# Half of a value projection moved between the first tiles of x, in an eight-core encoder block

## The chip, the cores and the metric

One Trainium2 chip; one program on its 8 cores, each with its own data and no traffic between them. The time is the device time, in microseconds (us), of the slowest core.

## The reference, cut to what matters

One encoder layer, applied to two requests of 512 tokens (64 columns by 8 rows), D_MODEL = 1024, head width 64, float32:

```
h = rms_norm(x) * norm_attn_g
proj = h @ w_in          # 512 qa | 128 ka | 128 va | 512 qb | 512 kb | 512 vb
group A: per-head rms_norm of qa, ka; rotary; attention of 8 heads over 512 keys
group B: attention of 8 heads over an 8 x 16 window of the grid, plus a bias
y = concat(rms_norm(ya), rms_norm(yb));  x = x + y @ w_out
x = x + relu(rms_norm(x) @ w_up)^2 @ w_down      # 1024 -> 4096 -> 1024
return rms_norm(x) * final_norm_g
```

## The kernel before, in words

Each core owns 128 tokens (16 grid columns by 8 rows) of one request; tokens are ordered so that its own tile is tile 0, the near columns of the window are tile 1, and tiles 2 and 3 are the rest. Queries are needed for tile 0, group B's keys and values for tiles 0 and 1, group A's keys and values for all four.

**Precision.** Every product is made of three TensorE (PE) passes. A weight piece of 128 rows lands in `w_raw`; ScalarE (ACT) rounds it into `w_hi` (the cast, line 855), VectorE (DVE) subtracts to give `w_lo` (line 1064); PE then multiplies hi by hi, hi by lo, lo by hi. `split(n)` on ACT and `split(n)` on DVE are these two steps for piece `n`. PE waits with `hi_split` for the cast and with `wait_piece(n)` for the low part.

**Pieces.** All weights stream through one numbered list, issued in that order by SyncE (SP), each engine handling it in the same order. Before the change the order for `w_in` is:

- pieces 0 to 7 (`IN_KV`): x, transposed, tile k (512 columns), with the 256 columns of `w_in` for group A's keys and values and the gain beside it, 384.5 KB; `x_hi` and `x_lo` are made from it (lines 869, 1078), 12 PE passes of 256 columns (line 556), and ACT squares x (line 863) for the mean square;
- pieces 8 to 11 (`IN_QA`): two k-steps of group A's queries each, 512 KB, 6 passes of 512 columns;
- pieces 12 to 19 (`IN_QK`): group B's queries and keys, one k-step each, 512 KB, 9 passes of 512 columns (lines 576, 580);
- pieces 20 to 23 (`IN_V`): group B's values, two k-steps each, 512 KB, 12 passes of 512 columns (`values_in(k)` is half a piece; lines 536 to 538);
- then `w_out` (`OUT`, 8 pieces), and 64 pieces of `w_up` and `w_down`.

`w_raw` has 13 slots, so piece n of 13 and above is loaded when piece n - 13 is used (`w_used`, counted up by PE piece by piece; `AFTER`); `w_hi` has 8 slots, so the cast of piece n waits for the use of piece n - 8. The slots of the x tiles are also held until x is squared (`x_sq_ready`, line 485). SP puts the tables after the fourth piece of `IN_QK`, `ident` after the eighth, and waits for `x_ms_ready` (line 511) before bias half 0, piece 22, bias half 1 and piece 23; the bias shares its memory with `x_sq`.

**Mean square.** DVE adds the eight squared tiles pairwise (`add_squares`, line 1074); PE sums over partitions with four matmuls against ones (line 595), after the first k-step of `IN_QK`; ACT takes the root (877), DVE the reciprocal (`rstd`, 1092). ACT then scales group A's projections out of PSUM into `pj` (883, 885), squares them (889, 890); DVE sums per head (1096), ACT takes the root (895), DVE the reciprocal (`hr`, 1099). DVE then scales the heads (1114, 1116), rotates keys (1121, 1125, 1142) and queries (1132, 1135, 1149). These DVE steps stand among `split` calls, by hand.

**Attention.** PE runs `values_in(0)` and `values_in(1)`, transposes group B's queries and keys (`turn`, 605), which ACT took out of PSUM first (`qkb`, 903), runs `values_in(2)` and `(3)`, then `scores(i)` for pairs of heads (0 to 3 group B, 4 to 7 group A; lines 619 to 623) with `values_in(4)` to `(7)` between them. For each head DVE adds the bias and takes the maximum (1190, or 1183 for group A), ACT takes the exponent (929, 933), PE transposes the probabilities (`turn_probs`, 637), ACT or DVE copies them back (`keep_turned`, 945, 1203), PE multiplies by the values (`values_b`, 649, `values_a`, 662). `values_b(0)` needs `vb`, which ACT and DVE take out of PSUM (973, 1237) when all eight `values_in` are done. Group A's queries and keys are transposed (`PREP_QA`, `PREP_KA`) once they are rotated. The order of all of this is written out by hand on each engine. Then come the output projection, and up and down products of the MLP, with PE as the engine that is always busy.

Of the kernel before, what the change touches and what calls it, by code (L numbers as in the profile page):

```python
# [58 lines left out]
IN_KV = 0  # L59
IN_QA = IN_KV + DT  # L60
QA_PIECES = DT // 2
IN_QK = IN_QA + QA_PIECES
IN_V = IN_QK + DT
V_PIECES = DT // 2
OUT = IN_V + V_PIECES
# [51 lines left out]
QB_BANK, KB_BANKS, STAT_BANK, VB_BANKS = 5, (3, 4), 6, (6, 7)  # L117
# [91 lines left out]
def encoder_program(nc, xkv_in, x_in, w_in, bias_c, final_gain, w_out, w_up, w_down, tables_c,  # L209
                    ident_c, y_out):  # L210
    with ExitStack() as ctx:
# [188 lines left out]
        def piece(n):  # L400

            if n < IN_QA:
                return xkv_in[n * P:(n + 1) * P, :]
# [3 lines left out]
            if n < IN_V:  # L407
                k = n - IN_QK
                return w_in[k * P:(k + 1) * P, A_COLS:A_COLS + QK_COLS]
            if n < OUT:  # L410
                k = 2 * (n - IN_V)
                return w_in[k * P:(k + 2) * P, A_COLS + QK_COLS:].rearrange("(k p) c -> p k c", p=P)
# [11 lines left out]
        def width(n):  # L424
            return KV if n < IN_QA else D
# [14 lines left out]
        def held(n, ring, late, early):  # L440
            if n < IN_QA:
                return ring[:, SLOT[n], SEQ:SEQ + KV]
# [9 lines left out]
        def x_raw(k):  # L452
            return w_raw[:, SLOT[IN_KV + k], 0:SEQ]

        def x_gain(k):
            return w_raw[:, SLOT[IN_KV + k], SEQ + KV:X_ROW]
# [23 lines left out]
        def _(sp):  # L480
            def load_piece(n):
# [3 lines left out]
                if n >= RAW_SLOTS and SLOT[n] < DT and landings(n) == 2:  # L485

                    sp.wait_ge(x_sq_ready, SLOT[n] + 1)
                dst, src = w_raw[:, SLOT[n], 0:X_ROW] if n < IN_QA else raw(n), piece(n)
# [4 lines left out]
            for n in range(IN_KV, IN_QA):  # L493
                load_piece(n)
# [5 lines left out]
            for n in range(IN_QK + 4, IN_V):  # L500
# [12 lines left out]
            load_piece(IN_V + 2)  # L513
            load_bias(1)
            load_piece(IN_V + 3)
# [17 lines left out]
        def _(pe):  # L533
# [14 lines left out]
            for _ in range(WARM_UP):  # L548
                nc.tensor.matmul(ps[STAT_BANK][:, 0:P], ones[:, :], ones[:, :], start=True, stop=True)
# [9 lines left out]

            for k in range(DT):  # L560
                n = IN_KV + k
# [7 lines left out]
                project_kv(k, x_hi, lo(n), False, k == DT - 1).then_inc(w_used, 1)  # L569

# [14 lines left out]
            for k in range(DT):  # L585
                mm = passes(IN_QA + k // 2, k, ((QA_BANK, 0, k % 2 * QA_COLS),), k == 0, k == DT - 1)
# [4 lines left out]
            for k in range(DT):  # L591
                if k == 1:
                    pe.wait_ge(x_sq_sum, 7)
                    for t in range(TILES):
                        mm = nc.tensor.matmul(ps[STAT_BANK][:, t:t + 1], x_sq[:, 0, tok(t)], ones[:, 0:1],
                                              start=True, stop=True)
                    mm.then_inc(x_ms_ready, 1)
# [70 lines left out]
            pe.wait_ge(x_rms_ready, 1)  # L668

            def values_in(k):  # L670
                n, cols = IN_V + k // 2, slice(k % 2 * V_COLS, (k % 2 + 1) * V_COLS)
                wait_piece(n)
                for t in range(2):
                    mm = three(ps[VB_BANKS[t]][:, :], x_hi[:, k, tok(t)], x_lo[:, k, tok(t)], hi(n)[:, cols],
                               lo(n)[:, cols], k == 0, k == DT - 1)
                if k % 2:
                    mm.then_inc(w_used, 1)

            values_in(0)
            values_in(1)  # L680
# [16 lines left out]
            turn_probs(0)  # L697
            values_in(6)
# [5 lines left out]
            turn_probs(1)  # L704
            values_in(7)

# [726 lines left out]
```

## Time and profile before

| | us |
|---|---|
| three runs | 194.82, 196.0, 217.12; median 196.0 |
| the profiled execution, its own time | 196.24 |
| its span, slowest core (core 0) | 194.5 |
| spans of all cores | 193.1 to 194.5 |
| busy, core 0: PE, DVE, ACT | 181.9, 152.8, 146.6 |

The span is from the first to the last instruction of core 0; 1.74 us of the execution's own time lie around it. PE counts as busy while its matmuls overlap, so a share of 94% is not 94% of its peak. The rows below are all of core 0.

### The profile page before, as it was taken

How to read it: one execution, taken by the hardware profiler on the slowest of the kernel's cores; microseconds unless marked ns; L12 is line 12 of the kernel's file. 1: busy time of each engine (PE TensorE's matmuls, PEld its weight loads, DVE VectorE, ACT ScalarE, POOL GpSimd, SP SyncE). 2: the span in 40 equal slices, each digit the busy share in tenths (PEclk: the TensorE clock that was granted, in tenths of full speed). 3: DMA queues.
4: the chain of work that ended last, by engine and by line, in shares of the span. 5: the costliest groups of instructions: out<-in, count | busy, mean ns of one | idle time of the engine just before them, and what ended most of it. 6: DMA issues, size and time to landing. Idle time of an engine off the chain costs nothing.

```text
span 194.5 us, 2737 instructions; the slowest of 8 cores (193.1 to 194.5 us)
## 1 busy us (share of the span) xinstructions
PE 181.9 (94%) x980; PEld 150.7 (78%) x980; DVE 152.8 (79%) x208; ACT 146.6 (75%) x231; POOL 12.3 (6%) x13
## 2 busy tenths in 40 slices
PE   7679689999999999999999999999999999999980
PEld 7679358778868788988687888888888888888880
DVE  0469694699793989718999999999969999599521
ACT  3778564987829896989369999998789777996112
POOL 0000001400000000067000000000000000000130
PEclk9999999999999999999999999999999999999997
DMA  5999999999999999307999999999999999991003
GB/s 134 265 314 251 324 333 282 339 284 312 332 342 301 297 305 410 143 0 175 309 270 336 340 292 334 321 349 329 295 322 322 372 319 320 325 350 53 0 3 108
DMA packets 16158, 52.56 MB, mean 270 GB/s; under 512 B 1680, under 2 KB 2064, under 8 KB 16144
## 3 DMA queue, kind: packets, MB, share of 16 engines
q1 hardware_dynamic: 16144, 52.38, 84.7%
q8 instruction: 8, 0.13, 0.3%
q14 instruction: 6, 0.05, 0.1%
HBM read 51.85 MB, written 0.52 MB: 269 GB/s over the span
## 4 chain that ended last, share of the span: by engine, by line
PE 69%; DVE 9%; DMA 8%; ACT 7%; issue 3%; SPq 2%; ACTq 0%; DVEq 0%
PE ps L536 18%; PE ps L538 17%; PE ps L537 17%; DMA w_raw<-w_in 8%; DVE w_lo L1064 5%; PE ps L576 5%; PE ps L662 3%; PE ps L580 3%; ACT w_hi L855 2%; SPq L491 2%; PE ps L792 2%; PE ps L637 2%; DVE x_sq L1074 1%; ACT probs L933 1%; PE ps L605 1%
## 5 line engine op out<-in xcount | busy, mean ns | idle before, releaser
L1064 DVE TENSOR_TENSOR w_lo<-w_raw,w_hi 128x1024 fp32r<-128x1024 f32 (+1 forms) x63 | 70.1, 1145 | 7.5 <-ACT w_hi L855 6.8
L855 ACT CAST w_hi<-w_raw 128x1024 fp32r<-128x1024 f32 (+1 forms) x66 | 62.2, 980 | 9.3 <-DMA w_raw<-w_in 5.6
L1064 DVE TENSOR_TENSOR late_lo<-late_raw,w_hi 128x1024 fp32r<-128x1024 f32 x24 | 28.0, 1222 | 4.3 <-ACT w_hi L855 4.2
L536 PE MATMUL ps<-w_hi,uT_hi 128*128 128x512 f32 (+1 forms) x72 | 26.7, 371 | 0.0
L538 PE MATMUL ps<-w_hi,uT_lo 128*128 128x512 f32 (+1 forms) x72 | 26.4, 367 | 0.0
L855 ACT CAST w_hi<-late_raw 128x1024 fp32r<-128x1024 f32 x24 | 24.2, 1056 | 2.4 <-PE ps L538 2.4
L536 PE MATMUL ps<-w_hi,x1T_hi 128*128 128x512 f32 x64 | 25.4, 397 | 0.0
L538 PE MATMUL ps<-w_hi,x1T_lo 128*128 128x512 f32 x64 | 25.0, 390 | 0.0
L537 PE MATMUL ps<-w_lo,x1T_hi 128*128 128x512 f32 x42 | 16.4, 390 | 0.0
L537 PE MATMUL ps<-late_lo,uT_hi 128*128 128x512 f32 (+1 forms) x44 | 15.9, 362 | 0.0
L538 PEld LDWEIGHTS ps<-w_hi,uT_lo 128*128 128x128 f32 x72 | 13.5, 188 | 2.4
L536 PEld LDWEIGHTS ps<-w_hi,uT_hi 128*128 128x128 f32 x72 | 13.5, 188 | 2.3
L536 PEld LDWEIGHTS ps<-w_hi,x1T_hi 128*128 128x128 f32 x64 | 12.0, 188 | 2.9 <-DVE w_lo L1064 0.3
L538 PEld LDWEIGHTS ps<-w_hi,x1T_lo 128*128 128x128 f32 x64 | 12.0, 188 | 2.6
L1078 DVE SCALAR_TENSOR_TENSOR x_lo<-w_raw,x_hi 128x512 fp32r<-128x512 f32 x8 | 6.0, 751 | 9.4 <-ACT x_hi L869 9.4
L580 PE MATMUL ps<-w_lo,x_hi 128*128 128x512 f32 x32 | 10.4, 406 | 1.4 <-DVE w_lo L1064 1.2
L576 PE MATMUL ps<-w_hi,x_hi 128*128 128x512 f32 x32 | 10.2, 401 | 1.2 <-ACT w_hi L855 1.1
L537 PE MATMUL ps<-w_lo,uT_hi 128*128 128x512 f32 (+1 forms) x28 | 10.5, 374 | 0.0
L1375 POOL TENSOR_TENSOR w_lo<-w_raw,w_hi 128x1024 fp32r<-128x1024 f32 x3 | 7.1, 2406 | 47.9 <-ACT w_hi L855 47.9
L576 PE MATMUL ps<-w_hi,x_lo 128*128 128x512 f32 x32 | 9.9, 392 | 0.0
L869 ACT ACTIVATE x_hi<-w_raw 128x512 fp32r<-128x512 f32 x8 | 5.7, 718 | 5.1 <-DMA w_raw<-xkv 5.1
L580 PEld LDWEIGHTS ps<-w_lo,x_hi 128*128 128x128 f32 x32 | 5.9, 188 | 4.4 <-DVE w_lo L1064 3.3
(147 smaller groups left out, 334.0 us busy)
## 6 DMA issues: line engine op xcount, KB each, us to landing
w_raw<-w_up SPq DMA_DIRECT2D x21, 512.0 KB, 16.2
late_raw<-w_down SPq DMA_DIRECT2D x19, 512.0 KB, 14.7
w_raw<-w_in SPq DMA_DIRECT2D x16, 512.0 KB, 16.9
w_raw<-w_down SPq DMA_DIRECT2D x13, 512.0 KB, 17.5
w_raw<-w_out SPq DMA_DIRECT2D x8, 512.0 KB, 17.8
w_raw<-xkv SPq DMA_DIRECT2D x8, 384.5 KB, 9.6
early_raw<-w_up SPq DMA_DIRECT2D x6, 512.0 KB, 12.8
late_raw<-w_up SPq DMA_DIRECT2D x5, 512.0 KB, 10.7
```

The source lines that it names most:

```text
L491: sp.dma_start(dst, src).then_inc(landed(n)[0], 16)
L536: nc.tensor.matmul(out, a_hi, b_hi, start=first, stop=False, skip_group_check=shared)
L537: nc.tensor.matmul(out, a_hi, b_lo, start=False, stop=False, skip_group_check=shared)
L538: return nc.tensor.matmul(out, a_lo, b_hi, start=False, stop=last, skip_group_check=shared)
L576: nc.tensor.matmul(ps[bank][:, :], x[:, k, tok(t)], hi(n)[:, c0:c0 + BANK], start=first and x is x_hi, stop=False)
L580: mm = nc.tensor.matmul(ps[bank][:, :], x_hi[:, k, tok(t)], lo(n)[:, c0:c0 + BANK], start=False, stop=last)
L662: mm = nc.tensor.matmul(ps[Y_BANKS[GRP_A]][:, h * HD:(h + 1) * HD], turned[:, b % T_SLOTS, tok(t)], pj_kv[:, v0:v0 + HD], start=(t == 0), ...
L855: nc.scalar.copy(hi(n), raw(n)).then_inc(hi_split, 1)
L869: nc.scalar.mul(x_hi[:, k, :], x_raw(k), x_gain(k)).then_inc(x_hi_ready, 1)
L1064: nc.vector.tensor_tensor(lo(n), raw(n), hi(n).bitcast(F32), ALU.subtract).then_inc(lo_dve, 1)
L1078: nc.vector.scalar_tensor_tensor(x_lo[:, k, :], x_raw(k), x_gain(k), x_hi[:, k, :].bitcast(F32), ALU.mult, ALU.subtract).then_inc(x_lo_rea ...
L1375: nc.gpsimd.tensor_tensor(lo(n), raw(n), hi(n).bitcast(F32), ALU.subtract).then_inc(lo_pool, 1)
```

## The change

The two first pieces of group B's values go to places 2 and 5 of the list, behind x tiles 1 and 3; `values_in(0)` to `(3)` run there on PE, and ACT and DVE split these pieces there. The x tiles take places 0, 1, 3, 4 and 6 to 9, `IN_QA` 10 to 13, `IN_QK` 14 to 21, and the two last value pieces 22 and 23, now one behind the other ahead of bias half 1. The matmuls of the mean square run in the middle of group A's queries (before k-step 4) instead of after the first k-step of `IN_QK`; they use bank 3 (`KB_BANKS[0]`), since bank 6 holds values, so PE's first k-step of `IN_QK` waits until ACT has read them. The scaling out of PSUM, the head norms and the rotary steps stand earlier by one or more splits on ACT and DVE, with both rotations ahead of the last two splits of `w_in`. In the attention, `values_in(4)` and `(5)` stand where `(0)` and `(1)` did, `(6)` after the transposes, `(7)` after `scores(1)`; nothing is left of them behind `scores(2)`. The transposes of group A come ahead of `turn_probs(0)`, `scores(3)` ahead of `turn_probs(1)`, and `vb`, `PREP_QA` and `PREP_KA` ahead of the copies on ACT and DVE. No computation and no transfer is added or removed.

```diff
-IN_KV = 0
-IN_QA = IN_KV + DT
+V_PIECES = DT // 2
+EARLY_V = 2
+KV_AT = (0, 1, 3, 4, 6, 7, 8, 9)
+V_AT = (2, 5, 22, 23)
+IN_QA = DT + EARLY_V
-STAT_BANK = 6
+STAT_BANK = KB_BANKS[0]
...
 SP:
-            load_piece(IN_V)
-            load_piece(IN_V + 1)
             sp.wait_ge(x_ms_ready, 1)
             load_bias(0)
-            load_piece(IN_V + 2)
+            load_piece(IN_QEND)
+            load_piece(IN_QEND + 1)
             load_bias(1)
-            load_piece(IN_V + 3)
...
 PE:
                 project_kv(k, x_hi, lo(n), False, k == DT - 1).then_inc(w_used, 1)
+                if k in (1, 3):
+                    values_in(k - 1)
+                    values_in(k)
...
             for k in range(DT):
+                if k == 4:
+                    pe.wait_ge(x_sq_sum, 7)
+                    for t in range(TILES):
+                        mm = nc.tensor.matmul(ps[STAT_BANK][:, t:t + 1], x_sq[:, 0, tok(t)], ones[:, 0:1],
+                                              start=True, stop=True)
+                    mm.then_inc(x_ms_ready, 1)
                 mm = passes(IN_QA + k // 2, k, ((QA_BANK, 0, k % 2 * QA_COLS),), k == 0, k == DT - 1)
             for k in range(DT):
-                if k == 1:
+                if k == 0:
+                    pe.wait_ge(x_rms_ready, 1)
...
-            pe.wait_ge(x_rms_ready, 1)
-            values_in(0)
-            values_in(1)
+            values_in(4)
+            values_in(5)
             (turn PREP_QB, PREP_KB0, PREP_KB1)
-            values_in(2)
-            values_in(3)
+            values_in(6)
             scores(0)
-            values_in(4)
             scores(1)
-            values_in(5)
+            values_in(7)
             scores(2)
-            turn_probs(0)
-            values_in(6)
             turn(PREP_QA); turn(PREP_KA)
-            turn_probs(1)
-            values_in(7)
+            turn_probs(0)
             scores(3)
+            turn_probs(1)
+            values_b(0)
             scores(4)
             turn_probs(2)
-            values_b(0)
...
 ACT:
                 if k:
                     square_x(k - 1)
+                if k in (1, 3):
+                    split(V_AT[k // 2])
...
-            splits(IN_QK + 5, IN_QK + 6)
-            splits(IN_QK + 6, IN_V + 2)
+            splits(IN_QK + 5, IN_QEND + 1)
             nc.scalar.activation(table_load[:, 1:2], eps[:, :], ACT.Exp)
-            act.wait_ge(w_used, IN_V)
+            act.wait_ge(w_used, IN_QEND)
             (qkb out of PSUM)
...
             exponents(0)
             exponents(1)
+            act.wait_ge(w_used, OUT)
+            nc.scalar.mul(vb[:, 0, :], ps[VB_BANKS[0]][:, :], rstd[:, 0:1]).then_inc(vb_ready, 1)
+            prep_high(PREP_QA, ...)
+            prep_high(PREP_KA, ...)
             keep_turned(0)
             exponents(2)
...
 DVE:
             scale_heads()
-            split(IN_V + 1)
+            split(IN_QK + 5)
             rotate_keys()
-            split(IN_V + 2)
+            split(IN_QK + 6)
             add_key_parts()
+            split(IN_QK + 7)
+            rotate_queries()
+            split(IN_QEND)
+            add_query_parts()
+            split(IN_QEND + 1)
             (prep_low of QB, KB0, KB1)
-            split(IN_V + 3)
-            rotate_queries()
-            add_query_parts()
```

## Rows read from the trace of the kernel before

**Rows 1.** The page's first line: span and instructions

```profile
span 194.5 us, 2737 instructions; the slowest of 8 cores (193.1 to 194.5 us)
```

**Rows 2.** Windows: stretch, length, busy per engine (instructions), PE clock, DMA share, GB/s

```profile
6.00:12.60 6.60, 4.98 (x36) 4.45 (x36) 3.25 (x7) 4.23 (x9) 0.00 (x0) 1.00 0.95 300
12.60:19.60 7.00, 6.96 (x57) 6.94 (x58) 6.60 (x13) 6.20 (x13) 0.00 (x0) 1.00 0.98 265
28.40:47.30 18.90, 18.82 (x85) 15.19 (x86) 14.41 (x16) 13.86 (x20) 2.69 (x2) 1.00 1.00 303
57.30:65.00 7.70, 7.70 (x53) 5.83 (x52) 4.75 (x17) 6.40 (x18) 0.00 (x0) 1.00 0.98 312
65.00:72.50 7.50, 7.50 (x63) 6.47 (x63) 6.96 (x11) 7.50 (x17) 0.00 (x0) 1.00 0.96 290
97.00:180.00 83.00, 83.00 (x382) 68.33 (x381) 77.96 (x80) 73.36 (x92) 0.00 (x0) 1.00 0.95 308
```

**Rows 3.** Timeline of ACT, opening: start, length, line, idle before and releaser

```profile
7.10 0.72 ACT L869 ACTIVATE x_hi<-w_raw 128x512 fp32r<-128x512 f32 x1 [1.22 <-DMA w_raw<-xkv]
...
11.48 0.72 ACT L869 ACTIVATE x_hi<-w_raw 128x512 fp32r<-128x512 f32 x1 [1.11 <-DMA w_raw<-xkv]
...
17.26 0.72 ACT L869 ACTIVATE x_hi<-w_raw 128x512 fp32r<-128x512 f32 x1
...
20.18 1.04 ACT L855 CAST w_hi<-w_raw 128x1024 fp32r<-128x1024 f32 x1 [1.38 <-DMA w_raw<-w_in]
...
25.27 1.05 ACT L855 CAST w_hi<-w_raw 128x1024 fp32r<-128x1024 f32 x1 [0.28 <-DMA w_raw<-w_in]
...
28.87 1.05 ACT L855 CAST w_hi<-w_raw 128x1024 fp32r<-128x1024 f32 x1 [1.32 <-DMA w_raw<-w_in]
```

**Rows 4.** Chain of work that ended last, 41 to 52: start, length, what

```profile
41.19 1.38 PE ps L576 x6
...
50.05 1.31 PE ps L605 x12
```

**Rows 5.** Timeline of ACT, 44 to 48

```profile
44.34 1.06 ACT L855 CAST w_hi<-w_raw 128x1024 fp32r<-128x1024 f32 x1 [1.18 <-DMA w_raw<-w_in]
45.42 1.28 ACT L899 ACT_TABLE_LOAD   x1
...
47.37 1.26 ACT L903 ACTIVATE qkb<-ps,rstd 128x512 f32<-128x512 f32 x2 [0.45 <-PE ps L580]
```

**Rows 6.** Timeline of the DMA queue's issues (SP), 32 to 34

```profile
32.84 0.95 SPq L491 DMA_DIRECT2D w_raw<-w_in  x1
```

**Rows 7.** DMA issues of that stretch: count, size, us to landing

```profile
w_raw<-w_in SPq DMA_DIRECT2D x1, 512.0 KB, 15.0
```

**Rows 8.** Timeline of DVE, 40 to 57

```profile
40.35 4.63 DVE L1064 TENSOR_TENSOR w_lo<-w_raw,w_hi 128x1024 fp32r<-128x1024 f32 x4
44.90 0.68 DVE L1114 TENSOR_TENSOR pj<-pj,hr 128x512 f32<-128x512 f32 x1
...
47.85 0.89 DVE L1125 TENSOR_TENSOR rt<-pj,tab_k 128x128 f32<-128x128 f32 x4
...
55.45 0.76 DVE L1135 TENSOR_TENSOR rt<-pj,tab_q 128x256 f32<-128x256 f32 x2
```

**Rows 9.** Timeline of all engines, 56.8 to 65

```profile
56.86 0.42 DVE L1190 CUSTOM_DVE_ANT_0 sB<-ps,biasm 128x256 f32<-128x256 f32 x1
...
57.32 0.51 ACT L929 ACTIVATE probs<-sB,negmax 128x256 f32<-128x256 f32 x1 [4.28 <-DVE negmax L1190]
...
58.33 0.19 PEld L619 LDWEIGHTS ps<-kbT_hi,qbT_hi 64*128 64x128 f32 x2 [0.37 <-issue]
...
59.00 0.42 DVE L1190 CUSTOM_DVE_ANT_0 sB<-ps,biasm 128x256 f32<-128x256 f32 x1 [0.68 <-PE ps L623]
...
64.96 0.51 ACT L929 ACTIVATE probs<-sB,negmax 128x256 f32<-128x256 f32 x1 [0.59 <-DVE negmax L1190]
```

**Rows 10.** Timeline of the DMA queue's issues (SP), 68 to 100

```profile
85.68 0.33 SPq L491 DMA_DIRECT2D w_raw<-w_up  x1
```

More of the change, by code:

```diff
@@ L491, in load_piece @@
                 sp.dma_start(dst, src).then_inc(landed(n)[0], 16)
-            for n in range(IN_KV, IN_QA):
+            for n in range(IN_QA):
                 load_piece(n)
@@ L499, in _ @@
             sp.dma_start(tables[:, :], tables_c).then_inc(tables_landed, 16)
-            for n in range(IN_QK + 4, IN_V):
+            for n in range(IN_QK + 4, IN_QEND):
                 load_piece(n)
             sp.dma_start(ident[:, :], ident_c).then_inc(ident_landed, 16)
-            load_piece(IN_V)
-            load_piece(IN_V + 1)
             def load_bias(i):
@@ L548, in _ @@
             for _ in range(WARM_UP):
[L549 removed]
+                nc.tensor.matmul(ps[KB_BANKS[0]][:, 0:P], ones[:, :], ones[:, :], start=True, stop=True)
             def project_kv(k, x, w, first, last):
@@ L558, in project_kv, with values_in @@
                 return mm
+            def values_in(k):
+                n, cols = V_AT[k // 2], slice(k % 2 * V_COLS, (k % 2 + 1) * V_COLS)
+                wait_piece(n)
+                for t in range(2):
+                    mm = three(ps[VB_BANKS[t]][:, :], x_hi[:, k, tok(t)], x_lo[:, k, tok(t)], hi(n)[:, cols],
+                               lo(n)[:, cols], k == 0, k == DT - 1)
+                if k % 2:
+                    mm.then_inc(w_used, 1)
             for k in range(DT):
-                n = IN_KV + k
+                n = KV_AT[k]
                 pe.wait_ge(x_hi_ready, k + 1)
@@ L597, in _ @@
                     mm.then_inc(x_ms_ready, 1)
+                mm = passes(IN_QA + k // 2, k, ((QA_BANK, 0, k % 2 * QA_COLS),), k == 0, k == DT - 1)
+                if k % 2:
+                    mm.then_inc(w_used, 1)
+            for k in range(DT):
+                if k == 0:
+                    pe.wait_ge(x_rms_ready, 1)
                 mm = passes(IN_QK + k, k, ((QB_BANK, 0, 0), (KB_BANKS[0], 0, BANK), (KB_BANKS[1], 1, BANK)), k == 0,
@@ L878, in _ @@
                                  scale=1.0 / D).then_inc(x_rms_ready, 1)
-            split(IN_QK + 2)
+            splits(IN_QA + 3, IN_QK + 2)
             act.wait_ge(rstd_ready, 1)
@@ L883, in _ @@
             nc.scalar.mul(pj_q, ps[QA_BANK][:, :], rstd[:, 0:1]).then_inc(pj_ready, 1)
+            split(IN_QK + 2)
             for t in range(TILES):
@@ L886, in _ @@
                               rstd[:, t:t + 1]).then_inc(pj_ready, 1)
-            split(IN_QK + 3)
             act.wait_ge(pj_ready, 1 + TILES)
@@ L891, in _ @@
                                  ACT.Square).then_inc(head_sq_ready, 1)
-            split(IN_QK + 4)
+            splits(IN_QK + 3, IN_QK + 5)
             act.wait_ge(hss_ready, 1)
```

92 lines of the change are left out of this document (38 added, 54 removed).

## The prediction

> **What bounds the kernel now.** All times are in us. I read the page first, then the windows, then the timelines of ACT, DVE and SP, with the chain of waits for what releases what. The span is 194.5 [rows 1]; the windows [rows 2] split it into regimes. From 97 to 180 PE is busy for 83.00 of 83.00: the MLP only follows whatever comes before it. In front of it the transfers are busy all the time (share 0.95 to 1.00). From 6.0 to 12.6 PE works 4.98 of 6.60, as it waits for tiles of x; from 12.6 to 19.6 it is full; after that the query pieces of group A set the pace (ACT idle for transfers 1.38 ahead of 20.18 and 1.32 ahead of 28.87 [rows 3]); from 28.4 to 47.3 it is full again (18.82 of 18.90). In the attention PE shows 7.70 of 7.70, but from 65.0 to 72.5 ACT is also at 7.50 of 7.50, and this ACT run starts with the exponent at 64.96 [rows 9]. So the time at which this exponent starts (unit 6) carries to the end. SP takes up the transfers of the MLP's weights, stopped by full buffers, at 85.68 [rows 10], released by PE; if all of that comes earlier together, nothing collides. I therefore follow the change up to the exponent of unit 6, and count the difference there as the gain.
>
> **Prices.** A pass of 512 columns takes 1.38 / 6 = 0.23 [rows 4], so a group B query/key piece (9 passes) 2.07, a value piece (12) 2.76, half of one 1.38, a k-step of group A's queries (3) 0.69. A pass of 256 columns takes 7.0 / 57 = 0.12 [rows 2], an x tile (12) 1.45. A cast on ACT is 1.05 long and the next starts after about 0.95 [rows 3, 5]. A low part on DVE is 4.63 / 4 = 1.15 [rows 8].
>
> **Part 1, the value pieces move forward.** Four pieces of the 512-column form land between 17.26 at the latest and 25.27 [rows 3]: 2.0 each. V0 follows the tile of 7.10, so it lands near 9.1, its cast ends at 10.1, its low part at 11.3; PE has finished two tiles by 9.7 and waits 1.6 (before, it also waited here). Tile 3 lands at 11.5 + 2.0 = 13.5, V1 at 15.5, cast to 16.5, low part to 17.6. PE: V0 11.3 to 14.1, two tiles to 17.0, waits 0.6, V1 17.7 to 20.4, four tiles to 26.2. Two value pieces are 5.5 of PE work; the tiles end 6.2 later than at about 20.0 before (PE was full up to 19.6). What is got back is the later idleness. Group A's queries land 4.0 later: 20.18 becomes 24.2, 25.27 becomes 29.3. The first low part is there at 26.3, just as PE is free; the second at 28.2 (0.2 lost), the mean-square matmuls take 0.8, the last low part is at 32.5, behind ACT's root, where PE waits 0.7. The group ends at 33.4.
>
> **Part 2, group B's queries and keys.** Their first lands at 30.5. From 28.87 to 44.34 [rows 3, 5] eight 512 KB pieces, the tables and the ident arrive, 8.9 pieces in 15.5, or 1.74 each. In the new order the same bytes stand ahead of the last of these pieces as stood ahead of V1, so it still lands at 44.3 and the others at about 32.5, 34.1, 35.8, 38.9 (tables between), 40.6 and 42.4. First piece on PE 33.4 to 35.5; each further one 2.07, with cast and low part ready by calculation within a few tenths of need (the fourth low part at 40.4 for a need at 41.1, the last at 48.6 for 49.3). PE ends at 35.5 + 7 x 2.07 = 50.0, against 47.33 before: 2.7 later, for 5.5 of work moved. Half of the moved work is absorbed. SP isn't late: it now waits for counts that PE reaches at 24.8 for the last piece, and for the mean square at about 29.9; before, this piece went out at 32.84 [rows 6], later than it will now, and the transfers stayed busy.
>
> **Part 3, the new edge at the third value piece.** Its transfer was issued at 32.84 and took 15.0 [rows 6, 7], so it lands at 47.84, and there the queue position is unchanged. The cast ends at 48.9. DVE: after the fourth low part at 40.4 one more low part (1.15), the head reciprocal (0.2), scaling 2 x 0.6, low part, rotation of keys 0.6 + 0.9, low part, sum 0.6, low part, rotation of queries 0.6 + 0.76, low part [rows 8]: 40.4 + 5 x 1.15 + 0.2 + 1.2 + 1.5 + 0.6 + 1.36 = 51.0. PE ends at 50.0 and waits 1.1 on DVE. Nobody on PE can pass, since the transposes are queued behind. Moving the rotation costs this wait and gains nothing alone: PE needs its results only behind `scores(2)`, which started at 58.33 [rows 9]. ACT, behind the cast, loads the exponent table (1.28 + 0.2 [rows 5]) to 50.4, once hidden before QK ended and now partly open, and takes `qkb` out by 52.2. PE needs it only at 51.1 + 2.76 = 53.9, so 1.7 of slack cover it. Transposes 1.31 [rows 4] to 55.2, `values_in(6)` to 56.6, `scores(0)` starts. In the trace the maximum starts 0.67 behind the start of the scores and the exponent 0.46 behind that [rows 9]: exponent 0 at 57.75, where it was at 57.32. Up to here the change costs 0.4.
>
> **Part 4, between exponent 0 and exponent 6.** Before, this took 64.96 - 57.32 = 7.64, and ACT was busy 6.40 of 7.70 [rows 2]; it waited since PE had `values_in(6)` and `(7)`, 2.76, in front of `scores(3)`. These are gone: `scores(2)` starts at about 59.2 (before 58.33), but `scores(3)` at 60.8 has only transposes ahead of it. ACT's work is the same set in another order, and can run through: at most 6.36 (6.40 less the 0.04 behind 64.96), at least about 5.9, as an instruction without a wait starts about 0.1 ahead of its forerunner's end, and four or five waits go. Exponent 6 then starts between 63.65 and 64.1, that is 0.9 to 1.3 sooner. I take 1.1. From there ACT's list is that of before, so the edge passes on to the MLP.
>
> **Bounds.** Costs that no row of before shows: the landing of V0 and V1 (per piece from 1.7, a third of 25.27 - 20.18, to 2.9, the step 17.26 to 20.18 [rows 3]; taken 2.0, the mean over all four); PE's wait at the third value piece (0 to 2.0, taken 1.1); the bank wait before the first group B piece (0 to 0.6, taken 0, as the root is read 3 us before). Together they give -0.8 to +1.5 around the sum.
>
> **The sum.** 196.24 - 1.1 = 195.1 for the profiled execution, whose span is 194.5; the median of the runs, 196.0, is 0.24 lower, so 194.9.
>
> **A rule against it.** The new waits for V0 and at the third value piece are 1.6 and 1.1. In rows of before the granted clock stays at 1.00 in a stretch where PE idles 1.6 of 6.6 [rows 2]. The Trainium skill (TensorE: Matmul & The Clock Gate, the part on the clock gate) says that the array's rate is released by activity and falls to half, 1.2 GHz, after idleness. By this rule the early waits could bring the clock down; rival D works out what that means from rows.
>
> **Rivals.**
> A, the opening hides more. If the value pieces land after 1.7 each and the small waits of 0.2 and 0.7 in group A's queries close, group B's part ends at 48.6. Then the landing at 47.84 binds: cast 48.9, low part 50.05, everything 1.0 sooner than in my sum: 193.9. For it: DVE and ACT have room early (3.25 and 4.23 of 6.60 [rows 2]). Against it: the mean pace of the four query pieces, and each low part that I count as just in time.
> B, all moved PE work is gained. PE reads as full from 28.4 to 72.5, so 5.5 fewer would give 190.5. Against it: the third value piece lands at 47.84 wherever PE is, so its low part is at 50.05 at the earliest, and ACT's run up to exponent 6 needs 5.9.
> C, the slower side: nothing is absorbed, as arrivals and PE work don't interleave. Group B's part ends at 47.33 + 5.5 = 52.9 instead of 50.0; PE's wait of 1.1 is covered, so all is 1.8 later than in my sum: 0.7 slower than before, 196.7. It decides from an end at 52.2. For it: PE already has no idle time between 12.6 and 19.6, and each transfer behind V0 is 2 to 4 later. Against it: ACT's idleness for transfers between 19 and 29 [rows 3], which PE had to share.
> D, the clock falls to 1.2 GHz at V0's wait and stays there through V0, tiles 2 and 3, and V1: 8.4 of passes take 16.8, and with some 2 of idleness to absorb it the time is about 6 longer, 201. For it only the rule; against it the clock of 1.00 across the same kind of waits.
> E, that the change doesn't do what it says (no early work at all) is excluded by the code; a gain of nothing by equal terms lies within my own range.
>
> **How the numbers follow.** Chances: forecast 0.52 (own range 194.0 to 195.9), A 0.22, B 0.06, C 0.16, D 0.04. Two per cent of 196.0 is 3.9, which is about what a measurement can tell from no change. Faster by over that: B and a little of A, 0.07. Slower by over that: D and a tail of C, 0.05. Within: 0.88. The range 192.4 to 197.2 holds the forecast, A with its bounds and C with its bounds, and leaves out B and D.
>
> **What would show it.** Right: casts of V0 and V1 at about 9.1 and 15.5; group A's first cast at about 24.2; the last group B passes ending at about 50; PE idle for about 1 ahead of `values_in(4)`, released by DVE; exponent 0 near 57.7 and exponent 6 near 63.9; PE full from there to 180. Wrong: group B's part ending before 48.5 or after 52; the exponent of unit 6 sooner, but the output projection not; transfers late in the MLP, with PE waiting for low parts there; a granted clock under 1.00 before 30.

## The result, and the profile after

The kernel became slower by a small amount: median 196.75 us against 195.36 us for the kernel before on the same chip (8 runs each), a ratio of 1.0081, 95% interval [1.0061, 1.0101]. The forecast was 194.9; 196.75 lies inside its range, on the other side of no change. The 194.9 was worked out below the 196.0 of the three runs then known; below 195.36 the same gain of 1.1 gives 194.3. In some executions (1 of 62 of the kernel before, one chip at about 0.9 left out, 1 of 8 of the changed one, from none to all of those of a version below) pairs of cores ran at a granted clock of 0.81 from about 15 us on, with spans of 209 and more: the ratios leave such executions out and don't speak of how often they occur, and the cores outside this state are called undisturbed.

The page of the profiled execution (own time 196.83 us, of which I show the span, busy times and granted clock in 40 slices) first:

```profile
span 195.0 us, 2737 instructions; the slowest of 8 cores (192.1 to 195.0 us)
PE 182.5 (94%) x980; PEld 152.6 (78%) x980; DVE 153.3 (79%) x208; ACT 146.2 (75%) x231; POOL 13.3 (7%) x13
PEclk9988999999999999999999999999999999999998
```

The slowest core is now core 2; in [rows 1] the page stood for core 0. The busy times hardly differ, but the third and fourth slice of PEclk, 9.75 to 19.5 us, show an 8. The view by core shows that the eight cores no longer agree:

```profile
core 0: 193.3 us, clock 0.996
core 1: 192.1 us, clock 0.991
core 2: 195.0 us, clock 0.989
core 3: 194.8 us, clock 0.987
core 4: 194.6 us, clock 0.988
core 5: 192.2 us, clock 0.994
core 6: 192.9 us, clock 0.994
core 7: 194.7 us, clock 0.987
```

Before, all lay between 193.1 and 194.5. Now cores 0, 1, 5 and 6 are at 192.1 to 193.3, each 0.9 to 1.2 faster than it was, and cores 2, 3, 4 and 7 at 194.6 to 195.0, each 0.5 to 1.5 slower. The four slow ones have the lowest mean clocks. The windows of cores 0 and 2 (columns: window, its length, busy time and count of PE, PEld, DVE, ACT, POOL, then granted clock, DMA share, GB/s) say where:

```profile
core 0: us, PE busy (x) PEld busy (x) DVE busy (x) ACT busy (x) POOL busy (x), PEclk, DMA share, GB/s
12.00:13.00 1.00, 1.00 (x5) 0.82 (x6) 1.00 (x3) 0.77 (x2) 0.00 (x0) 1.00 0.92 324
13.00:16.00 3.00, 3.00 (x20) 2.66 (x19) 1.86 (x5) 2.68 (x5) 0.00 (x0) 1.00 1.00 354
16.00:17.00 1.00, 1.00 (x10) 1.00 (x10) 1.00 (x1) 1.00 (x3) 0.00 (x0) 1.00 1.03 342
...
97.00:179.00 82.00, 82.00 (x379) 67.54 (x377) 77.00 (x77) 72.78 (x91) 0.00 (x0) 1.00 0.92 307
...
core 2: us, PE busy (x) PEld busy (x) DVE busy (x) ACT busy (x) POOL busy (x), PEclk, DMA share, GB/s
12.00:13.00 1.00, 1.00 (x5) 0.82 (x6) 1.00 (x3) 1.00 (x3) 0.00 (x0) 0.99 0.96 325
13.00:16.00 3.00, 3.00 (x9) 2.32 (x8) 2.42 (x4) 2.56 (x5) 0.00 (x0) 0.50 1.00 323
16.00:17.00 1.00, 1.00 (x8) 0.90 (x7) 1.00 (x3) 1.00 (x3) 0.00 (x0) 0.80 1.02 308
```

PE is busy for 3.00 of 3.00 in 13 to 16 on both, but core 2 starts 9 matmuls there and core 0 starts 20. A busy share doesn't show a half clock; the count and the PEclk column do. On core 2 the clock is at its level of 1.2 GHz (0.50) for all of these 3 us, on core 0 at 2.4 GHz. The timeline of PE around V0, the first early value piece (start, length, then idle time before and releaser), core 0 above and core 2 below:

```profile
11.87 0.50 PE L538 MATMUL ps<-w_hi,x_hi 128*128 128x512 f32 x1 [2.43 <-DVE w_lo L1062]
...
14.29 0.39 PE L539 MATMUL ps<-w_lo,x_hi 128*128 128x512 f32 x1
14.52 0.39 PE L540 MATMUL ps<-w_hi,x_lo 128*128 128x512 f32 x1
14.74 0.64 PE L558 MATMUL ps<-w_hi,x_hi 128*128 128x256 f32 x4
...
11.90 0.50 PE L538 MATMUL ps<-w_hi,x_hi 128*128 128x512 f32 x1 [2.56 <-DVE w_lo L1062]
...
12.93 0.57 PE L539 MATMUL ps<-w_lo,x_hi 128*128 128x512 f32 x1
13.30 0.63 PE L540 MATMUL ps<-w_hi,x_lo 128*128 128x512 f32 x1
13.73 0.63 PE L538 MATMUL ps<-w_hi,x_hi 128*128 128x512 f32 x1
...
16.29 0.69 PE L558 MATMUL ps<-w_hi,x_hi 128*128 128x256 f32 x4
```

Both begin V0 within 0.03 us of each other, behind an idle stretch of 2.4 to 2.6. Core 0 is through in 14.74 - 11.87 = 2.87; core 2 changes from a spacing of 0.23 to one of 0.43 in the middle of V0 and needs 16.29 - 11.90 = 4.39, which is 1.52 more. The exponent of unit 6, to which the forecast followed the change, starts at 63.73 on core 0 and 65.18 on core 2: 1.45 of the 1.52 is still there 50 us later, and the end is 1.7 apart. From 97 to 179 PE is full [windows above, for core 0], as it was in [rows 2], so nothing behind it gives anything back. All eight cores say the same: from the start of V0 to exponent 6 it takes 51.70 to 51.86 on the four whose clock stayed up, and 53.26 to 53.32 on the four whose clock fell. So behind V0 the whole opening moves with its start, and the fall adds 1.5.

The same reading for all cores, exponent of unit 6 in cores 0 to 7. Before: 64.96, 63.78, 63.85, 63.79, 64.65, 63.64, 64.71, 63.65. After: 63.73, 62.52, 65.18, 65.13, 64.90, 62.65, 63.29, 65.16. Over the four whose clock stayed at 1.00 the mean goes from 64.27 to 63.05 (-1.22); over the four whose clock fell, from 63.99 to 65.09 (+1.11). Not all of the distance between the groups is the clock: cores 1 and 5 start V0 at 10.82 and 10.91, the six others at 11.56 to 11.90. And the -1.22 is that of one pair of profiled executions. Over all eight executions the undisturbed cores with a mean clock of 0.99 or more have a median span of 193.1, against 192.8 to 193.5 for the kernel before in three later sets of runs, on two chips that needn't be the same, so a gain of 1.2 at full clock is not shown in general. In the kernel before, the granted clock of all eight cores is 1.00 from 10 to 20.

For core 0, on which the forecast was worked out, the timeline of ACT answers to [rows 3, 5, 9]:

```profile
9.51 1.04 ACT L855 CAST w_hi<-w_raw 128x1024 fp32r<-128x1024 f32 x1 [1.35 <-DMA w_raw<-w_in]
...
14.80 1.05 ACT L855 CAST w_hi<-w_raw 128x1024 fp32r<-128x1024 f32 x1 [0.23 <-DMA w_raw<-w_in]
...
22.50 1.05 ACT L855 CAST w_hi<-w_raw 128x1024 fp32r<-128x1024 f32 x1 [0.17 <-DMA w_raw<-w_in]
...
46.76 1.05 ACT L855 CAST w_hi<-w_raw 128x1024 fp32r<-128x1024 f32 x1 [3.74 <-DMA w_raw<-w_in]
...
50.08 1.85 ACT L903 ACTIVATE qkb<-ps,rstd 128x512 f32<-128x512 f32 x3 [0.75 <-PE ps L594]
...
57.73 0.51 ACT L927 ACTIVATE probs<-sB,negmax 128x256 f32<-128x256 f32 x1 [1.71 <-DVE negmax L1191]
...
63.73 0.52 ACT L927 ACTIVATE probs<-sB,negmax 128x256 f32<-128x256 f32 x1
```

Group B's queries and keys end at 50.0 (`qkb` starts at 50.08), exponent 0 starts at 57.73, exponent 6 has no wait ahead of it any more. The wait at the third value piece is there on PE and DVE:

```profile
49.70 1.21 DVE L1062 TENSOR_TENSOR w_lo<-w_raw,w_hi 128x1024 fp32r<-128x1024 f32 x1
...
50.96 0.50 PE L538 MATMUL ps<-w_hi,x_hi 128*128 128x512 f32 x1 [0.93 <-DVE w_lo L1062]
```

### The profile page after: what moved, and what is told of

The parts are those of the page before. It is cut to its first block, busy times and chain, and to the rows that moved or that the text cites. A ratio compares the mean times of both kernels' runs of the same rounds, so it can differ in the third digit from the quotient of the medians.

```text
span 195.0 us, 2737 instructions; the slowest of 8 cores (192.1 to 195.0 us)
## 1 busy us (share of the span) xinstructions
PE 182.5 (94%) x980; PEld 152.6 (78%) x980; DVE 153.3 (79%) x208; ACT 146.2 (75%) x231; POOL 13.3 (7%) x13
## 4 chain that ended last, share of the span: by engine, by line
PE 75%; DVE 11%; ACT 6%; DMA 4%; issue 2%; SPq 0%; ACTq 0%; DVEq 0%
PE ps L538 18%; PE ps L540 18%; PE ps L539 18%; DVE w_lo L1062 7%; PE ps L558 4%; DMA w_raw<-w_in 4%; ACT w_hi L855 4%; PE ps L590 3%; PE ps L678 3%; PE ps L594 2%; PE ps L792 2%; PE ps L653 2%; DVE negmax L1184 2%; PE ps L621 1%; PE ps L635 1%
## 5 line engine op out<-in xcount | busy, mean ns | idle before, releaser
L855 ACT CAST w_hi<-late_raw 128x1024 fp32r<-128x1024 f32 x24 | 24.2, 1056 | 2.4 <-PE ps L540 2.4
L539 PE MATMUL ps<-w_lo,x1T_hi 128*128 128x512 f32 x42 | 16.4, 389 | 0.0
L538 PE MATMUL ps<-w_hi,x_hi 128*128 128x512 f32 x16 | 7.1, 447 | 3.5 <-DVE w_lo L1062 3.5
L590 PE MATMUL ps<-w_hi,x_hi 128*128 128x512 f32 x32 | 10.1, 395 | 0.0
L539 PEld LDWEIGHTS ps<-late_lo,uT_hi 128*128 128x128 f32 x44 | 8.3, 188 | 1.4
```

The costliest lines, as they stand in the source:

```text
L538: nc.tensor.matmul(out, a_hi, b_hi, start=first, stop=False, skip_group_check=shared)
L539: nc.tensor.matmul(out, a_hi, b_lo, start=False, stop=False, skip_group_check=shared)
L590: nc.tensor.matmul(ps[bank][:, :], x[:, k, tok(t)], hi(n)[:, c0:c0 + BANK], start=first and x is x_hi, stop=False)
L855: nc.scalar.copy(hi(n), raw(n)).then_inc(hi_split, 1)
```

## The experiments

Theory: the change gains about 1.2 us at the exponent of unit 6 where the clock stays up, and loses 1.5 where the long wait for V0 lets it fall; the slowest core is one of the latter. Rivals: the clock costs nothing, and the cores differ by their landings; or the gain itself is not what was forecast. A comparison within one run holds on its own; medians of different versions come in part from different chips.

### Fill the wait for V0

```diff
+                if k == 1:
+                    for _ in range(4):
+                        nc.tensor.matmul(ps[QB_BANK][:, 0:P], ones[:, :], ones[:, :], start=True, stop=True)
                 if k in (1, 3):
                     values_in(k - 1)
                     values_in(k)
```

> The changed kernel, with four more 128 x 128 products of ones by ones on TensorE between x tile 1 and the first value piece, into a bank that is still empty (0.46 us each, from eight of them in 3.78 us); nothing else differs. Theory (clock): the changed kernel is slow only because TensorE idles 2.3 to 2.8 us there and the granted clock then falls to half on some cores. The products fill 1.8 us of the idleness, so no core should show a granted clock under 1.00 before 20 us, all cores should have spans of 192.0 to 193.5, and the ratio to the kernel before should be about 0.993 (194.0 us), which is my forecast's gain of 1.1 us. Rival (path): the early pieces cost time by their place in the transfers and in the engines' order, and the lower clock is only there beside it; then the slow cores stay at 194.6 to 195.0 and the ratio stays at 1.008.

In all 8 executions some cores were at 0.81, so the measured ratio of 1.086 says nothing on this question. In the profiled one, cores 0 to 5 are undisturbed: the longest idle stretch just ahead of V0 is 1.88, and the granted clock is 1.00 all through. The four products took 1.05 there, not the 1.8 that I had counted on. Exponent 6 starts at 63.22 to 64.04 and their spans are 193.0 to 193.6. Over all executions 30 of 32 undisturbed cores have a mean clock of 0.99 or more, with a median span of 193.3; before on that chip 193.5. Of the kernel after, only 31 of 60 have it, with 193.1, and the 27 below 0.989 have 194.6. So the filler takes the fall away and with it the 1.5; but no more than 0.2 is left of gain in the median core. The part on the clock came as expected, the size of what remains did not. From V0's start to exponent 6 it takes 51.7 here too, as on the cores at full clock without the filler; but V0 starts at 11.5 to 12.3 where this was read, and the forecast had 11.3. So the second rival is right in part: with the clock held, the forecast gain isn't there either.

### Shorten the wait for V0

```diff
-                    values_in(k - 1)
-                    values_in(k)
+                    values_hi_first(k - 1)
...
+                pe.wait_ge(hi_split, n + 1)
+                for i in (k, k + 1):
+                    for x in (x_hi, x_lo):
+                        for t in range(2):
+                            nc.tensor.matmul(ps[VB_BANKS[t]][:, :], x[:, i, tok(t)], hi(n)[:, cols], ...)
+                wait_piece(n)
+                for i in (k, k + 1):
+                    for t in range(2):
+                        mm = nc.tensor.matmul(ps[VB_BANKS[t]][:, :], x_hi[:, i, tok(t)], lo(n)[:, cols], ...)
```

The passes that need only the cast stand ahead of the wait for the low part.

> The changed kernel, with the eight passes of each early value piece that need only the cast (x high and low by weight high) ahead of the wait for its low part, and the four others behind it; no other edit. TensorE can start on a value piece 1.2 us sooner. Theory (clock, decided by the length of the idle stretch): idleness ahead of the first value piece shrinks from 2.3 to 2.8 us to 1.1 to 1.6 us, as long as the waits of the kernel before, and the clock stays at 1.00 on all or nearly all cores; ratio about 0.991 to 0.993, since up to 1.2 us of passes also come sooner, most of which the later arrivals eat up. Rival (the clock falls for any wait at that place once the work behind it is dense): the fall to half remains on about half of the cores and the ratio is 1.00 or above.

Ratio 0.9987 [0.9959, 1.0015]: the loss is gone, a gain isn't shown. 74 of 78 undisturbed cores keep a mean clock of 0.99 or more, median span 192.4 against 193.5 before, so the typical core gains 1.1. In the profile only core 7's clock fell (exponent 6 at 63.97). On six cores exponent 6 lies at 62.3 to 63.4, and on core 4, at full clock, it is at 64.89 (span 194.6). Two waits of PE on core 4, and below them one on core 5 at the same step as the second:

```profile
27.84 0.50 PE L606 MATMUL ps<-w_hi,x_hi 128*128 128x512 f32 x1 [0.80 <-ACT w_hi L871]
...
33.62 0.50 PE L610 MATMUL ps<-w_lo,x_hi 128*128 128x512 f32 x1 [0.54 <-DVE w_lo L1078]
...
31.22 0.50 PE L610 MATMUL ps<-w_lo,x_hi 128*128 128x512 f32 x1 [0.53 <-DVE w_lo L1078]
```

Core 4 is 2.40 behind core 5 at 33.62 and 2.40 behind at exponent 6. Its lateness is made before that: among group A's queries PE waits for a cast that had itself waited 2.20 for its transfer. The third value piece adds nothing to it. It was cast as late as 49.31, after 3.46 of waiting for the transfer, but PE's wait there is 0.92 (0.91 to 1.15 over all cores), and DVE had no wait ahead of that low part. The slowest of eight cores is what counts; in this execution it is one with late landings in the opening, not one whose clock fell.

### The same wait in the kernel before, empty and filled

```diff
 (kernel before, PE, ahead of the third x tile)
+                if k == 2:
+                    pe.wait_ge(x_hi_ready, k + 3)
```

and once more with eight products of ones by ones, as above, ahead of this wait.

> The kernel before, with nothing of the change; TensorE only waits ahead of x tile 2 until x tile 4 is scaled (about 13 us instead of 9.4), an idle stretch of 3 to 3.5 us where it had 0 to 1. Theory (clock): the granted clock falls to about 0.5 on some cores for some 4 us behind the gap though no value piece has moved; these cores are later than the others by 1.5 to 2.5 us, and the program is slower than before by 1 to 3 us (ratio 1.005 to 1.015). Rival (the value pieces themselves): the clock stays at 1.00 on all cores and the lost time is only what the wait itself can't get back, 0 to 1 us.

> The same wait in the kernel before, with eight products of ones by ones (3.7 us) put ahead of the wait, so that TensorE has the same place in the order and is as late with the tiles, but isn't idle. Theory (clock): the clock is 1.00 on all cores, and the time differs from the kernel with the bare wait by the cost of the lower clock, 1 to 2.5 us less; against the kernel before, 0 to 1 us more. Rival: same time as with the bare wait.

Empty: 1.0048 [1.0030, 1.0065]. Filled: 1.0008 [0.9992, 1.0024]. Both against the same runs of before. With the wait empty (idle stretches of 2.69 to 4.18) the clock fell on seven of eight cores, filled on three. Over all executions 2 of 56 undisturbed cores keep a mean clock of 0.99 or more with the wait empty, and 43 of 74 with it filled. Windows of core 0 of the empty one:

```profile
11.00:14.00 3.00, 0.84 (x4) 0.84 (x5) 2.30 (x5) 3.00 (x7) 0.00 (x0) 0.60 1.00 296
14.00:17.00 3.00, 3.00 (x16) 3.00 (x16) 2.45 (x6) 2.51 (x6) 0.00 (x0) 0.50 0.97 301
17.00:20.00 3.00, 3.00 (x22) 3.00 (x22) 2.40 (x5) 2.90 (x6) 0.00 (x0) 0.76 0.99 285
```

and of the filled one:

```profile
11.00:14.00 3.00, 1.20 (x10) 1.01 (x9) 2.25 (x4) 3.00 (x7) 0.00 (x0) 1.00 1.00 275
14.00:17.00 3.00, 3.00 (x27) 3.00 (x26) 2.71 (x7) 3.00 (x7) 0.00 (x0) 1.00 0.96 313
17.00:20.00 3.00, 3.00 (x27) 3.00 (x26) 2.70 (x6) 2.90 (x5) 0.00 (x0) 1.00 1.05 391
```

Here the order of the work, the pieces and the wait itself are the same; the filler and the clock differ: 16 matmuls in 14 to 17 at 0.50, 27 at 1.00. The eight products took 1.95 and not the 3.7 of the expectation, so core 0 still idles 1.80 in one piece, and the three cores that fell idled 1.93 to 2.05. With the filler the lateness costs nothing that can be measured; the difference of 0.0040, 0.8 us of 196, goes with the clock, and is less than its full price, since cores fell with the filler too. Within the filled kernel the undisturbed cores at 0.99 or more have a median span of 193.4, the others 194.1, and the kernel before has 193.5. No line of the change is in these two kernels.

### The rotation behind the third value piece

```diff
-            rotate_queries()
             split(IN_QEND)
+            rotate_queries()
             add_query_parts()
```

> The changed kernel, with the low part of the third value piece ahead of the rotation of the queries on VectorE instead of behind it; no other edit. Theory (the wait of part 3 of the prediction): TensorE waits 0.93 us ahead of its fifth value step on every core, released by VectorE, since two rotary steps (1.35 us) stand ahead of that low part. Without them the wait falls to what the arrival of the piece leaves, 0 to 0.5 us on most cores, and on cores at full clock the exponent of unit 6 starts 0.4 to 0.9 us sooner than 62.5 to 63.7 us. The early clock is not touched, so about half of the cores still fall, and the ratio should be 1.003 to 1.006, against 1.008 for the change. Rival (the scaling of the queries and keys on ScalarE ends last, at 51.4 us, ahead of the transposes): nothing is gained, and the ratio stays at 1.008.

Again some cores of each execution were at 0.81, so the measured 1.0885 isn't read. On cores 2 to 5, which are undisturbed in the profile, PE's wait of 0.93 is gone, and from `qkb` to exponent 0 it takes 6.80 instead of 7.65. Core 3, PE and DVE:

```profile
47.98 0.84 PE L594 MATMUL ps<-w_lo,x_hi 128*128 128x512 f32 x3
48.66 0.39 PE L538 MATMUL ps<-w_hi,x_hi 128*128 128x512 f32 x1
...
46.09 2.35 DVE L1062 TENSOR_TENSOR w_lo<-w_raw,w_hi 128x1024 fp32r<-128x1024 f32 x2
48.36 0.69 DVE L1131 TENSOR_TENSOR rt<-pj,tab_q 128x512 f32<-128x512 f32 x1
```

The low part is done at 48.4, before PE asks for it, and the rotation follows with nobody waiting. Exponent 6 is at 61.67 and 62.54 on cores 3 and 5 (clock at 1.00), at 63.72 and 63.80 on cores 2 and 4 (clock fell). The wait costs 0.85 in the change, and the clock's loss stands beside it, untouched by this edit.

### The old order in the attention

The attention's part of the change is put back on PE, ACT and DVE; the early value pieces stay. On PE and ACT:

```diff
             scores(2)
+            turn_probs(0)
             (turn PREP_QA, PREP_KA)
-            turn_probs(0)
+            turn_probs(1)
             scores(3)
-            turn_probs(1)
-            values_b(0)
             scores(4)
             turn_probs(2)
+            values_b(0)
...
             exponents(1)
-            (vb, PREP_QA and PREP_KA out of PSUM)
             keep_turned(0)
             exponents(2)
+            (PREP_QA and PREP_KA out of PSUM)
             split(OUT)
+            (vb out of PSUM)
             exponents(3)
```

> The changed kernel with the attention's order of the kernel before on all three engines (copies, the scaling of the values and the transposes of group A in the old places); the value steps stay where the change puts them. Theory (part 4 of the prediction: the gain comes when ScalarE can run through from exponent 0 to exponent 6): the removal of two value steps alone isn't enough; the copies go back in front of the scaling on VectorE, and the distance from exponent 0 to exponent 6 grows from 6.0 us to about 7.0, with 7.6 in the kernel before; ratio 1.012 to 1.014. Rival (the removal of TensorE work alone gives it): the distance stays at 6.0 to 6.2 and the ratio at 1.008.

The times are 199.88 to 222.2, with some cores at 0.81 in half of the executions, so no ratio is given. Exponent 0 and exponent 6 of core 4:

```profile
57.48 0.51 ACT L927 ACTIVATE probs<-sB,negmax 128x256 f32<-128x256 f32 x1 [1.71 <-DVE negmax L1191]
...
65.12 0.51 ACT L927 ACTIVATE probs<-sB,negmax 128x256 f32<-128x256 f32 x1 [0.94 <-DVE negmax L1191]
```

It takes 65.12 - 57.48 = 7.64, and about that on every core; [rows 9] give 64.96 - 57.32 = 7.64 for the kernel before, and the kernel after takes 6.00. Taking work of the value projection out of this stretch gives nothing in it by itself; with the work gone, the new order in the attention gives all of the 1.64. I had expected 7.0. Whether the new order would give it with the two value steps still in place was not tried.

The old order shows a second thing. With the value steps gone, PE is idle there for 1.60 in one piece, on all eight cores, waiting for `kT_lo`. Core 2, PE, and then the windows of cores 2 and 4 behind it:

```profile
63.15 0.50 PE L635 MATMUL ps<-kT_hi,qT_hi 64*128 64x512 f32 x2 [1.60 <-DVE kT_lo L1170]
...
65.00:70.00 5.00, 5.00 (x23) 4.13 (x24) 3.91 (x8) 4.34 (x12) 0.00 (x0) 0.50 1.02 315
...
65.00:70.00 5.00, 4.64 (x40) 3.94 (x39) 5.00 (x11) 4.88 (x13) 0.00 (x0) 1.00 1.01 333
```

Behind this stretch the clock falls to 0.50 on cores 0 to 3 and 7, on core 2 from 64.4 to 91.7, which makes it the slowest (span 205.0). In the kernel before and in the changed one no idle stretch of PE between 60 and 100 is longer than 0.45, and the clock there is 1.00 on all cores. So an idle stretch in the middle of the kernel can cost the clock as the one ahead of V0 does, and the new order is also what keeps it out.

### Issue the last value pieces earlier

```diff
-            sp.wait_ge(x_ms_ready, 1)
-            load_bias(0)
             load_piece(IN_QEND)
             load_piece(IN_QEND + 1)
+            sp.wait_ge(x_ms_ready, 1)
+            load_bias(0)
             load_bias(1)
```

> The changed kernel, with the two last value pieces issued ahead of the wait for the mean square and of the first half of the bias; no other edit. In the changed kernel ScalarE stands idle up to 5.3 us for the third value piece, which lands at 47 to 49 us, with the table load and the scaling of queries and keys queued behind its cast. Theory (a landing that is late on some cores is a second cause of late cores): the piece lands 1.3 to 1.8 us sooner, ScalarE's wait shrinks by as much, and cores at full clock that were late by it come sooner by up to 1 us; for the others nothing changes, since VectorE's rotary steps hold that low part anyway. Ratio 1.004 to 1.008. Rival (nothing hangs on the landing): 1.008, and the scaling starts where it did. Against both: the bias lands 3.3 us later, near 49 us, which nobody needs before 56 us.

Ratio 1.0094 [1.0058, 1.0130], no better than the change itself. PE's wait at the third value piece is 0.92 to 0.94 on all cores, still released by DVE. The clock fell on six of eight cores; of the two others, core 2 is as late as they are (exponent 6 at 64.62), with a piece of group A cast at 26.44 after 2.84 of waiting for its transfer. So the landing isn't what this wait hangs on; the rotation is.

### All three edits together

> The changed kernel with three edits together: passes that need only the cast ahead of the low part in both early value pieces, the third value piece's low part ahead of the rotation of the queries, and the two last value pieces issued ahead of the bias. Theory: without idle stretches over 1.6 us in the opening the clock falls on few cores, and the wait of 0.93 us before the fifth value step is gone; exponent 6 starts at 61.8 to 62.8 us on cores at full clock, against 63.6 to 65.0 in the kernel before, so the spans are 191.3 to 192.3 and the ratio is 0.990 to 0.994. Rival (the slowest of eight cores is set by whichever still falls in clock or gets its transfers late): exponent 6 is as early on most cores but one of them stays late in most executions, and the ratio is 0.997 to 1.000.

Hi passes first, rotation behind the third value piece, and earlier issue: 0.9907 [0.9882, 0.9931]. It is faster than both kernels. All 42 undisturbed cores keep a clock of 0.99 or more; median span 191.15 against 193.0. Exponent 6 of the four undisturbed cores in the profile is at 61.08 to 62.24.

### Which of the three are needed

The first two edits alone, the three again, and the rotation edit with two filler products in the place of the first edit, ran on one chip whose granted clock was about 0.9 in every kernel, the one before as well (206.92).

> The changed kernel with two of the three edits of the best version: passes that need only the cast ahead of the low part in the early value pieces, and the third value piece's low part ahead of the rotation of the queries; the last value pieces stay behind the first half of the bias. Theory (the wait before the first value piece and the rotation are the two causes): ratio within 0.003 of the best version's 0.991, exponent 6 at 61.1 to 62.3 us on cores at full clock. Rival (the landing of the third value piece matters as soon as the rotation is out of its way): exponent 6 is 0.5 to 1.0 us later than in the best version and the ratio is 0.994 to 0.997, since low part and scaling now wait for the landing at 47 to 49 us.

> The best version (the changed kernel with all three edits) once more, to see whether 0.9907 stands beside the version without the earlier issue, on the same chip. Both theories: 0.988 to 0.994, the span of an undisturbed core at 190.7 to 191.9 us.

> The changed kernel with the low part of the third value piece ahead of the rotation, and two products of ones by ones (0.9 us) ahead of the first value piece, in which all passes still wait for the low part. Idle stretches of 2.3 to 2.8 us become two of at most 1.9 us. Theory (idleness decides): hardly any core shows a granted clock under 1.00 between 11 and 20 us, though the work of the value pieces starts no sooner than in the changed kernel; exponent 6 at 61.7 to 63.3 us, as on the cores at full clock with the rotation moved. Rival (the order of the passes decides, since dense passes start sooner): the clock falls on about half of the cores, as in the changed kernel.

Medians: 205.62, 205.56 and 207.17 (0.9937, 0.9934 and 1.001 of before). No verdict is possible; the first two are 0.06 apart. The filler gave nothing in this state. The first was run once more on another chip:

> The version with two edits once more, since the last comparison fell on a chip where every kernel, the one before too, ran at a granted clock of about 0.9. Theory (the earlier issue of the last value pieces adds nothing): on a chip at full clock the ratio is 0.988 to 0.994, as for the best version, and cores at full clock have spans of 190.7 to 192.0. Rival (it does add): 0.994 to 0.997.

0.9951 [0.9922, 0.9979], with 84 of 86 undisturbed cores at 0.99 or more, median span 191.3 against 192.8. Core 3, ACT, DVE and PE at the third value piece:

```profile
47.19 1.05 ACT L871 CAST w_hi<-w_raw 128x1024 fp32r<-128x1024 f32 x1 [6.23 <-DMA w_raw<-w_in]
48.28 1.23 DVE L1078 TENSOR_TENSOR w_lo<-w_raw,w_hi 128x1024 fp32r<-128x1024 f32 x1 [1.83 <-ACT w_hi L871]
49.56 0.50 PE L538 MATMUL ps<-w_hi,x_hi 128*128 128x512 f32 x1 [1.60 <-DVE w_lo L1078]
```

PE waits for this chain on four of the eight cores (0.16 to 1.60). With all three edits it has no wait there on any of the four undisturbed cores; on core 0:

```profile
44.72 1.06 ACT L871 CAST w_hi<-w_raw 128x1024 fp32r<-128x1024 f32 x1 [0.46 <-DMA w_raw<-w_in]
```

So once the rotation is out of the way, the landing becomes the edge on some cores, and issuing it earlier moves it. The two intervals overlap (0.9922 to 0.9931) and come from two chips, so what the third edit adds to the whole time is suggested and not settled.

## Why the prediction was wrong, by its own steps

The step that failed is the clock: the forecast let it stay at 1.00 through the wait for V0, and on four of eight cores it fell to 0.50 and cost 1.5.

- **What bounds the kernel** held. On core 0 exponent 6 came 1.23 earlier and its span 1.2 shorter, with PE full behind it.
- **Part 1** held in its course and was off in its landings. V0's cast began at 9.51 (said 9.1), V1's at 14.80 (15.5), group A's first at 22.50 (24.2). The last two came out sooner and had no effect, as PE was then full.
- **Part 2** gave the right end of queries and keys, 50.0, by two errors that cancel: V0 began at 11.87 instead of 11.3, and of the later waits of 0.6, 0.2 and 0.7 the trace has one of 0.53. The first of these errors matters, since all behind V0 moves with its start.
- **Part 3** held: wait 0.93 for DVE (1.1), exponent 0 at 57.73 (57.75). The third piece was cast at 46.76, not 47.84. That is no contradiction, because the rotation, and not the landing, was last.
- **Part 4** held: 6.00 from exponent 0 to exponent 6 (5.9 to 6.36). Its share is larger than the text made it: without the reordering nothing of these 1.64 is left, and they are more than the whole gain of core 0.
- **"A rule against it" failed**, and with it the chance of 0.04 for rival D. The text says: "against it the clock of 1.00 across the same kind of waits". They weren't the same kind. The 1.6 of idle time of before [rows 2] is split among the waits for x tiles, of which the longest on any core was 1.36; the stretch ahead of V0 is 2.34 to 2.75 in one piece on six cores. Part 1 sized it at 1.6, and on core 0 it was 2.43: landing 0.4 later, PE ready 0.3 sooner (9.44 for 9.7), cast and low part 0.1 longer. The Trainium skill (TensorE: Matmul & The Clock Gate, the part on the clock gate) says that idleness takes the array to half rate. On four of eight cores the trace agrees: 0.50 from 13 to 15 on each, on core 2 to 16. On two others with 2.43 and 2.75 of idle time it stayed at 1.00, so what else decides isn't shown.
- **Rival D's price** was too high. It said that the clock would stay down through V0, tiles 2 and 3 and V1, 6 us in all; the fall began in the middle of V0 and ended between 15 and 16.5, and its price is 1.5. With this price the rival would have stood at 194.9 + 1.5 = 196.4, within the range. That 196.75 lies in the range is luck: the range held it for other reasons.
- **The metric** made it decide. The forecast was worked out on core 0, the slowest before; the time is that of the slowest core after. If 1.45 is taken off the four fallen cores, an estimate, all eight stand at 63.73 or below, against 64.96 as the latest before: in this pair of executions the forecast's gain of 1.1 would have come. With the fall, four cores are at 64.90 to 65.18, and one would have been enough. The run with the filler bears this out in part: 64.04 is the latest of its six undisturbed cores. But its median core gained no more than 0.2, so the size of 1.1 isn't borne out even with the clock held.
- **Rival C** (nothing absorbed) is excluded, with `qkb` at 50.08; its 196.7 is close to the measured median for another reason. **Rival B** did not occur. **Rival A** did not on core 0; on cores 1 and 5 group B's part ended at 48.8 and 48.9, near its 48.6, but PE then waited 0.93 for DVE as everywhere, and not for the landing.
- **The bounds.** The text's own range, 194.0 to 195.9, isn't what its bounds of -0.8 to +1.5 give (194.1 to 196.4), and it doesn't hold a gain of nothing, 196.0, as the text says.

## What to carry to other kernels

Size each new idle stretch of PE on every core and as one piece, and count each stretch that is longer than any in the trace of before as a risk with a price, above all in the opening. If work is put behind a late operand, split it so that the passes which need only the early half go first, or fill the gap. Here the first of these gave 0.9987 in place of 1.0081; with an order on DVE that serves PE before the rotation it gave 0.9951, and with the earlier issue of the last value pieces too 0.9907, each against the kernel before on its own chip. If work is taken out of a place, look at what idle stretch it leaves there. Work out the time for the core that may become the slowest, not for the one that was.

## What the runs showed of the hardware

- A share of the cores takes the fall and others don't, with the same program and nearly the same idle time: 2.34 to 2.56 on those that fell, 2.43 and 2.75 on two that didn't, and 1.72 and 0.77 on the other two. In other versions cores fell behind 1.60 (old order in the attention) and 1.93 to 2.05 (wait filled), and one stayed at 1.00 behind 3.29 (wait empty).
- The half-clock stretch of core 2, from 13.0 to 16.4, costs 1.5 up to exponent 6 and isn't given back, since PE is full behind it. Half of the rate for PE's own work, 9 matmuls for 20 in 3 us, shows in the count and not in the busy share, which is 3.00 of 3.00 in both.
- PE late by the same wait, but with about half of it filled, costs 0.0008 [-0.0008, 0.0024] of the time, though three of eight cores in the profile still fell; left empty it costs 0.0048 [0.0030, 0.0065].
